# Expert SwiGLU blocks turned in pairs, eleven weight slots and three split buffers

## The edit

The experts' blocks are turned two at a time: at each even block n, between its halves, TensorE turns blocks n-2 and n-1 into one bank, and ScalarE and VectorE split both in one instruction each. The down projection runs two blocks behind gate and up, and the units of the stream are laid out in that order. Block numbers run on over the experts. The split buffers go from four to three pairs, with splits still made three units ahead; the raw slots go from eight to eleven, six of them before the experts. On ScalarE and VectorE the split of the next weight unit now stands ahead of the split of the turned blocks, where it stood behind it. The next expert's tokens are turned and copied two blocks later, four chunks at a time. `y_sb` moves into scratch memory, and the zeroing of the token rows starts later.

```diff
-RING_PRE = 3
-RING = 8
-SPLIT = 4
+MOE_BLOCKS = EXPERTS * FB
+TURNS = MOE_BLOCKS // 2 + 1
+TOKENS_TURN = 8
+RING_PRE = 6
+RING = 11
+SPLIT = 3
...
+def moe_gate_up_unit(j, half):
+    return (3 * j - 2 if j >= 2 else 2 * j) + half
+
+def moe_down_unit(j):
+    return 3 * j + (6, 4, 2)[max(j - (MOE_BLOCKS - 3), 0)]
...
+        def turned_at(n):
+            j = n % MOE_BLOCKS
+            return () if j < 2 else (n - 2, n - 1) if j % 2 == 0 else (n - 1,) if j == MOE_BLOCKS - 1 else ()
...
 ScalarE
-                for b in range(2, FB if last else FB + 2):
-                    n = FB * e + b
-                    hid_moe(n - 1)
-                    split_behind(expert_unit(n, "gate_up", 0), last)
...
-                    silu_moe(n)
-                    split_behind(expert_unit(n, "gate_up", 1), last)
...
-                    split_behind(expert_unit(n - 1, "down"), last)
+                for n in range(n0, n0 + MOE_BLOCKS):
+                    split_behind(expert_unit(n, "gate_up", 0))
+                    if turned_at(n):
+                        hid_moe(turned_at(n))
...
+                    split_behind(expert_unit(n, "gate_up", 1))
+                    silu_moe(n)
+                    if not last and b > TOKENS_TURN:
+                        tokens_out(e + 1, range(4 * (b - TOKENS_TURN - 1), 4 * (b - TOKENS_TURN)))
+                    if n >= n0 + 2:
+                        split_behind(expert_unit(n - 2, "down"))
 VectorE
-                    hid_lo_moe(n - 1)
-                    split_behind(expert_unit(n, "gate_up", 0), last)
...
-                    hid_moe(n)
-                    split_behind(expert_unit(n, "gate_up", 1), last)
...
-                    split_behind(expert_unit(n - 1, "down"), last)
+                    split_behind(expert_unit(n, "gate_up", 0))
+                    if turned_at(n):
+                        hid_lo_moe(turned_at(n))
...
+                    split_behind(expert_unit(n, "gate_up", 1))
+                    hid_moe(n)
...
+                    if n >= n0 + 2:
+                        split_behind(expert_unit(n - 2, "down"))
 TensorE
-                    gate_up(n, 0)
-                    turn_hid(n - 1)
-                    gate_up(n, 1)
-                    down(n - 1)
-                    if b == 6 and not last:
-                        turn_tokens(e + 1)
+                    gate_up(n, 0)
+                    if turned_at(n):
+                        turn_hid(turned_at(n))
...
+                    gate_up(n, 1)
+                    if n >= n0 + 2:
+                        down(n - 2)
+                    if b == TOKENS_TURN and not last:
+                        turn_tokens(e + 1)
```

More of the change, by code:

```diff
@@ L99 @@
 ROUTE_EXP, ROUTE_CHOSEN, ROUTE_STEPS, ROW_STEPS = 6, 11, 19, 37
-COMBINES = (4, 5, 6, 7)
+COMBINES = (6, 7, 8, 9)
 CONSTS = 5 * P + LOG + 4 * HD + 6 * EXPERTS
@@ L129, in expert_unit, with turned_with, turn_count @@
 def expert_unit(n, what, half=0):
-    second, n = divmod(n, EXPERTS * FB)
-    at = gate_up_unit(n, half) if what == "gate_up" else down_unit(n, EXPERTS * FB)
+    second, n = divmod(n, MOE_BLOCKS)
+    at = moe_gate_up_unit(n, half) if what == "gate_up" else moe_down_unit(n)
     return second * MOE_UNITS + at
+def moe_gate_up_unit(j, half):
+    return (3 * j - 2 if j >= 2 else 2 * j) + half
+def moe_down_unit(j):
+    return 3 * j + (6, 4, 2)[max(j - (MOE_BLOCKS - 3), 0)]
+def turned_with(n):
+    first = n - n % 2
+    return (n,) if first % MOE_BLOCKS == MOE_BLOCKS - 2 else (first, first + 1)
+def turn_count(n):
+    second, j = divmod(n, MOE_BLOCKS)
+    return FB + TURNS * second + (j // 2 + 1 if j < MOE_BLOCKS - 2 else j - MOE_BLOCKS // 2 + 2)
 def rows_of(e):
@@ L187, in trunk @@
         cst = sb("cst", [P, CONSTS])
-        y_sb = sb("y_sb", [P, D])
         rows = sb("rows", [P, 256])
@@ L217, in trunk @@
         probT = scratch[:, 4 * LOG:6 * LOG].rearrange("p (b n) -> p b n", b=2)
+        y_sb = scratch[:, D:2 * D]
         silu = scratch[:, 0:512].rearrange("p (b n) -> p b n", b=2)
@@ L391, in moe_used, with hid_bank, hid_moe_ps, hid_moe_hi @@
             eng.wait_ge(used, PRE + m + 1)
+        def turned_at(n):
+            j = n % MOE_BLOCKS
+            return () if j < 2 else (n - 2, n - 1) if j % 2 == 0 else (n - 1,) if j == MOE_BLOCKS - 1 else ()
+        def hid_bank(blocks):
+            return 5 if blocks[0] % MOE_BLOCKS == MOE_BLOCKS - 1 else 4
+        def hid_moe_ps(blocks):
+            return ps[:, hid_bank(blocks), 0:256 * len(blocks)].rearrange("p (b c n) -> p b c n", c=2, n=P)
+        def hid_moe_hi(blocks):
+            return hid_hi[:, blocks[0] % 2:blocks[-1] % 2 + 1, :, 0:P]
+        def hid_moe_lo(blocks):
+            return hid_lo[:, blocks[0] % 2:blocks[-1] % 2 + 1, :, 0:P]
         def units_of(b):
@@ L438, in _ @@
                 load(u)
-                i = u - DENSE_U
+                i = u - DENSE_U - 8
                 if i == 0:
@@ L442, in _ @@
                 if 0 <= i < 2 * EXPERTS:
-                    sp.dma_start(xs[i * P:(i + 1) * P, :], y_sb[:, :]).then_inc(xs_zeroed, 16)
+                    sp.dma_start(xs[i * P:(i + 1) * P, :], y_sb).then_inc(xs_zeroed, 16)
             for m in range(RING):
@@ L681, in _ @@
             blocks(B_KV)
+            act.wait_ge(xs_zeroed, 16 * 2 * EXPERTS)
             attention(1)
@@ L698, in hi_moe, with tokens_out @@
                 nc.scalar.activation(w_hi[:, (PRE + m) % SPLIT, :], raw_at(s, UNIT), ACT.Copy).then_inc(hi_made, 1)
-            def tokens_out(e, buf):
-                for c in range(KC):
+            def tokens_out(e, chunks=range(KC)):
+                first = e % 2 * P
+                for c in chunks:
                     if c % 4 == 0:
-                        act.wait_ge(gathered, (2 * e + c // 4 + 1))
-                    nc.scalar.activation(x_hi[:, c, buf * P:(buf + 1) * P],
+                        act.wait_ge(gathered, 2 * e + c // 4 + 1)
+                    nc.scalar.activation(x_hi[:, c, first:first + P],
                                          ps[:, 6 + c // 4, (c % 4) * P:(c % 4 + 1) * P], ACT.Copy,
@@ L710, in silu_moe @@
                 moe_used(act, expert_unit(n, "gate_up", 1))
-                act.wait_ge(hid_done, (T * FB + n - 1))
+                act.wait_ge(hid_done, T * FB + n - 1)
                 nc.scalar.activation(silu[:, n % 2, :], ps[:, 2 + n % 2, 0:256], ACT.Silu).then_inc(silu_done, 1)
[L714 to L720, removed]
@@ L722, in split_behind, with hid_moe @@
-            def split_behind(m, last):
-                if not last or m + AHEAD < MOE_UNITS * (m // MOE_UNITS + 1):
-                    hi_moe(m + AHEAD)
-            def expert(e, last):
-                for b in range(2, FB if last else FB + 2):
-                    n = FB * e + b
-                    hid_moe(n - 1)
-                    split_behind(expert_unit(n, "gate_up", 0), last)
[L733 to L738, removed]
-                    silu_moe(n)
-                    split_behind(expert_unit(n, "gate_up", 1), last)
-                    if b == FB:
-                        y_rows_out(e)
-                    split_behind(expert_unit(n - 1, "down"), last)
-                if last:
-                    hid_moe(FB * e + FB - 1)
-                    y_out_of_psum(e)
+            def hid_moe(blocks):
+                n = blocks[-1]
+                act.wait_ge(hid_turned, turn_count(n))
+                if n >= 2:
+                    moe_used(act, expert_unit(n - 2, "down"))
+                nc.scalar.activation(hid_moe_hi(blocks), hid_moe_ps(blocks), ACT.Copy).then_inc(hid_hi_made, 1)
@@ L748, in y_rows_out, with split_behind, pick_out @@
+            def split_behind(m):
+                if m // MOE_UNITS == (m + AHEAD) // MOE_UNITS:
+                    hi_moe(m + AHEAD)
+            def pick_out(e):
+                act.wait_ge(block_turned, TURNED + e // EXPERTS + 1)
+                nc.scalar.activation(pickT[:, :], ps[:, 5, 0:256], ACT.Copy)
+                nc.scalar.activation(slot_gate, ps[:, 5, 256:257], ACT.Copy).then_inc(turned_out, 1)
             def y_rows_out(e):
@@ L769, in experts @@
                         hi_moe(m)
[L770 to L781, removed]
+                tokens_out(e0)
+                for n in range(n0, n0 + MOE_BLOCKS):
+                    e, b = divmod(n, FB)
+                    last = e == e0 + EXPERTS - 1
+                    split_behind(expert_unit(n, "gate_up", 0))
+                    if turned_at(n):
+                        hid_moe(turned_at(n))
+                    if last and b == PICKS_TURN + 1:
+                        pick_out(e)
+                    if e > e0 and b == 2:
+                        y_rows_out(e - 1)
+                    split_behind(expert_unit(n, "gate_up", 1))
[4 more added lines that the diff above has]
+                        split_behind(expert_unit(n - 2, "down"))
+                hid_moe((n,))
+                y_out_of_psum(e)
             experts(0)
```

(138 more changed lines are left out.)

## What the kernel has to compute

```python
def swiglu(x, w_gate_up, w_down):
    gu = x @ w_gate_up
    g, u = jnp.split(gu, 2, axis=-1)
    return (jax.nn.silu(g) * u) @ w_down

def moe_swiglu(x, w_router, w_gate_up, w_down):
    logits = (x @ w_router).astype(jnp.float32)
    top_vals, top_idx = lax.top_k(logits, TOP_K)
    gates = jax.nn.softmax(top_vals, axis=-1)
    combine = jnp.sum(jax.nn.one_hot(top_idx, N_EXPERTS, dtype=jnp.float32)
                      * gates[..., None], axis=-2).astype(x.dtype)
    out = jnp.zeros_like(x)
    for e in range(N_EXPERTS):
        out = out + combine[..., e:e + 1] * swiglu(x, w_gate_up[e], w_down[e])
    return out
```

## Baseline

| | before |
|---|---|
| median of 3 runs | 1309.73 us (1307.93 to 1310.88) |
| profiled execution, its own time | 1310.47 us |
| its span in the profile | 1308.6 us |
| TensorE busy | 1240.7 us (95%) |
| VectorE busy | 953.0 us (73%) |
| ScalarE busy | 836.9 us (64%) |
| TensorE's share of the chain that ended last | 83% |
| DMA, mean over the span | 284 GB/s |

### Profiler output for the unedited kernel

How to read it: one execution, slowest core, us unless ns; L and a number is a source line. 1 busy time by engine, 2 the same in 40 slices (tenths; PEclk the granted TensorE clock), 3 DMA queues, 4 the chain that set the end, 5 groups by cost and what they waited for, 6 DMA issues and landing times.

```text
span 1308.6 us, 16447 instructions
## 1 busy us (share of the span) xinstructions
PE 1240.7 (95%) x5838; PEld 1019.1 (78%) x5838; DVE 953.0 (73%) x1133; ACT 836.9 (64%) x950; POOL 235.3 (18%) x117
## 2 busy tenths in 40 slices
PE   7999999999999898969999999999999999999994
PEld 6787788888787776757887887888878888888883
DVE  5696644333453556868889889889888988898894
ACT  5436654444467545747777777777777777777772
POOL 5571246555344110020000000000000000000100
PEclk9999999999999998989999999999999999999997
DMA  7443469655425107897999999999999999999971
GB/s 261 156 161 113 138 243 315 207 182 189 157 101 203 55 33 322 321 403 289 391 376 354 404 376 345 408 369 359 406 351 383 397 352 378 376 365 370 411 293 50
DMA packets 54958, 371.81 MB, mean 284 GB/s; under 512 B 6480, under 2 KB 6752, under 8 KB 12512
## 3 DMA queue, kind: packets, MB, share of 16 engines
q1 hardware_dynamic: 51680, 359.21, 72.4%
q0 software_dynamic: 3168, 11.54, 2.2%
q10 hardware_dynamic: 32, 0.02, 0.0%
HBM read 355.52 MB, written 15.20 MB: 283 GB/s over the span
## 4 chain that ended last, share of the span: by engine, by line
PE 83%; DVE 8%; ACT 4%; DMA 3%; issue 2%; POOL 0%; DVEq 0%; SPq 0%; ACTq 0%; POOLq 0%
PE ps L1363 26%; PE ps L1365 25%; PE ps L1364 25%; DVE w_lo L1086 3%; PE ps L1649 1%; ACT w_hi L698 1%; DMA xs<-xhat,row_at 1%; DVE x_lo L1148 1%; DVE scratch L969 1%; ACT scratch L624 1%; DVE x_lo L825 1%; DMA xhat<-xs 1%; PE ps L1482 1%; PE ps L1626 1%; PE ps L1445 1%
## 5 line engine op out<-in xcount | busy, mean ns | idle before, releaser
L1086 DVE TENSOR_TENSOR w_lo<-raw,w_hi 128x2048 fp32r<-128x2048 f32 x261 | 591.2, 2289 | 80.1 <-ACT w_hi L698 73.0
L698 ACT ACTIVATE w_hi<-raw 128x2048 fp32r<-128x2048 f32 x261 | 490.4, 1913 | 0.0
L1363 PE MATMUL ps<-w_hi,x_hi 128*128 128x512 f32 x1152 | 460.2, 400 | 6.5 <-DVE w_lo L1086 5.5
L1365 PE MATMUL ps<-w_hi,x_lo 128*128 128x512 f32 x1152 | 450.2, 391 | 0.0
L1364 PE MATMUL ps<-w_lo,x_hi 128*128 128x512 f32 x1152 | 449.4, 390 | 0.0
L1363 PEld LDWEIGHTS ps<-w_hi,x_hi 128*128 128x128 f32 x1152 | 216.7, 188 | 50.6 <-DVE w_lo L1086 7.1
L1365 PEld LDWEIGHTS ps<-w_hi,x_lo 128*128 128x128 f32 x1152 | 216.4, 188 | 46.0
L1364 PEld LDWEIGHTS ps<-w_lo,x_hi 128*128 128x128 f32 x1152 | 216.9, 188 | 41.6
L1261 POOL TENSOR_TENSOR w_lo<-raw,w_hi 128x640 fp32r<-128x640 f32 (+2 forms) x70 | 173.4, 2480 | 261.8 <-ACT w_hi L482 261.7
L798 DVE TENSOR_TENSOR w_lo<-raw,w_hi 128x1408 fp32r<-128x1408 f32 (+3 forms) x73 | 137.0, 1885 | 113.6 <-ACT w_hi L482 113.5
L1363 PE MATMUL ps<-w_hi,hid_hi 128*128 128x512 f32 x440 | 172.6, 392 | 1.8 <-DVE hid_lo L1161 1.8
(11 more groups left out here) (195 smaller groups left out, 796.6 us busy)
## 6 DMA issues: line engine op xcount, KB each, us to landing
raw<-moe_stream SPq DMA_DIRECT2D x264, 1024.0 KB, 7.1
raw<-pre_stream SPq DMA_DIRECT2D x67, 1024.0 KB, 4.9
xs<-y_sb SPq DMA_DIRECT2D x16, 512.0 KB, 9.3
xhat<-xs POOLq DMA_DIRECT2D x7, 512.0 KB, 11.5
ys<-y_sb POOLq DMA_DIRECT2D x7, 512.0 KB, 8.6
h<-x SPq DMA_DIRECT2D x1, 1024.0 KB, 5.1
out<-xhat SPq DMA_DIRECT2D x2, 512.0 KB, 2.7
cst<-consts SPq DMA_DIRECT2D x1, 600.0 KB, 9.7
```

The costliest lines, as they stand in the source:

```text
L698: nc.scalar.activation(w_hi[:, (PRE + m) % SPLIT, :], raw_at(s, UNIT), ACT.Copy).then_inc(hi_made, 1)
L1086: nc.vector.tensor_tensor(w_lo[:, i, :], raw_at(s, UNIT), w_hi[:, i, :].bitcast(F32), ALU.subtract).then_inc(lo_made_dve, 1)
L1363: pe.matmul(dst, xh, wh, start=first, stop=False)
L1365: return pe.matmul(dst, xl, wh, start=False, stop=last)
```

## A guess before measuring

The prediction took TensorE as the bound in the expert stage, busy 99.22 us of 100. From 1309.7 us it added 86 (wait) and 10 (token copies), took off 5 (turns) and 4 (ring): 1397 us, range 1372 to 1424.

## Timing with the edit

Change in run time: +9.9%.

| | before | after |
|---|---|---|
| median | 1308.99 us (1307.93 to 1310.88, 4 runs) | 1440.65 us (1432.57 to 1443.83, 4 runs) |
| ratio to before | | 1.0995, 95% interval 1.0947 to 1.1042 |
| span in the profile | 1308.6 us | 1438.0 us |
| TensorE busy | 1240.7 us (95%) | 1300.4 us (90%) |
| mean granted clock of TensorE | 0.987 | 0.951 |

A forecast was written before the change was run, and what follows sets the result against it.

The forecast's parts named there:

- The wait of 2.0 us in each pair, 86 us: Experts' down projection after the turn: TensorE stands still 2.0 us for the hidden residue, in 43 pairs, adding 86 us.
- the estimate of 0.7 us: VectorE in each even block: making the pair's hidden residue, twice 256 columns wide, was estimated to take 0.7 us.
- Half of the turns gone, 5 us: Expert stage on TensorE: turning in pairs gives back about 0.1 us for each of 43 pairs, some 5 us.
- The deeper ring, 4 us: Ahead of the experts: the deeper ring of raw slots touches TensorE's waits only there and saves 4 us.
- Token copies in a tight loop, 10 us: Between experts: 8 token copies on each engine lie in the tight loop, adding seven times about 1.5 us, 10 us.

## Review

### Why the prediction was wrong, though the wait was as predicted

**The main cause.** The change made 1309 us into 1441 us because TensorE stands idle 42 times, about 1.8 us each and 77.5 us in all, for the low part of the turned blocks (before: 1.8 us in all). VectorE makes it only behind a weight split, and with three split buffers that split cannot begin before the unit three earlier is used. Behind 31 of the 42 waits the granted clock then falls to 0.50 for some 3.4 us. Both conditions are needed for the wait. With the old order on ScalarE and VectorE alone put back the kernel took 1306.3 us, with no such wait; with four split buffers and eight slots put back and the new order kept, 1287.8 us. Buffers and slots were not put back apart, but no wait of ScalarE for a split in the experts ended with a load.

**The wait of 2.0 us in each pair, 86 us: right.** An ordinary pair with the clock up took 18.9 us against 16.81 with four buffers, 2.09 more. Of the 42 periods from the first pair's turn on, 41 hold this wait, which makes 86 us; the first took 1.9 us more for a wait of another kind, 88 us together. The 682 ns of the double-width residue met the estimate of 0.7 us.

**The clock behind the wait: the step that failed.** The prediction let TensorE restart at full speed and had no term for a slower clock. The profile shows 3.39 us at a granted clock of 0.50 behind an idle time of 1.81 us, and a pair of 20.51 us instead of 18.89: 1.62 us more in 30 pairs, 49 us. That this is the idle time's doing was shown by filling it: with eight unread matmuls in each wait of the first seven experts the down projection started no earlier, the clock stayed at 1.00 there and the kernel took 1393.0 us, 48 less. The Trainium skill (TensorE: Matmul & The Clock Gate, section Part 1: The HAM clock gate) says that the throttled state is the default and activity releases it, with 1.2 and 2.4 GHz as the two levels. This case agrees: its stretches have granted clocks of 0.50 and 1.00, and matmuls put into the wait kept it at 1.00. The profile before already had cases to read (columns: stretch, length, busy us and instructions of TensorE, its weight loads, VectorE, ScalarE, GpSimd, then granted clock, DMA share, GB/s). One is a wait of 9.85 us for token rows, with a granted clock of 0.70 in the 5.13 us behind it. The other, ahead of the routing, is nearly as short as the forecast wait: 2.28 us idle, and behind it 3.40 us at 0.50.

```profile
574.99:584.84 9.85, 0.01 (x1) 0.01 (x1) 4.03 (x2) 1.30 (x1) 1.14 (x2) 0.64 1.01 426
584.84:589.97 5.13, 5.13 (x21) 4.43 (x22) 0.00 (x0) 0.00 (x0) 0.00 (x0) 0.70 0.98 400
499.77:502.05 2.28, 0.00 (x1) 0.03 (x1) 1.66 (x4) 2.28 (x7) 0.00 (x0) 1.00 1.00 420
502.60:506.00 3.40, 3.40 (x18) 2.07 (x17) 1.82 (x7) 2.10 (x5) 0.00 (x0) 0.50 1.02 424
```

**Half of the turns gone, 5 us: wrong, it is nothing.** Four transposes took 0.67 - 0.23 = 0.44 us, two took 0.23; a pair without a wait took 16.81 us against 2 x 8.41 = 16.82 before. The cost goes with the transposes, 0.11 us each in TensorE's order of starts, and not with the turns. The Trainium skill (TensorE: Matmul & The Clock Gate, section Part 4: PE-mode transpose) has about 275 ns as the duration of a 128x128 bf16 transpose in one kernel's context; the transposes here, in float32, have a median of 272 ns.

**The deeper ring, 4 us: wrong.** The products that gather the first expert's tokens started at 515.0 us instead of 511.3. The first pair was turned at 538.5 us, at 537.7 with three buffers and the old order, and at 533.4 with four buffers and eight slots. Three buffers with eleven slots lost some 5 us up to there; which of the two does it was not tried.

**Token copies in a tight loop, 10 us: too large.** Against the kernel with four buffers and eight slots the 42 pairs took 140.1 us longer; waits (88) and clock (49) leave 3 to 4 us for them.

**What was not in the sum: a gain of 21 us.** The prediction had no term for turning the tokens two blocks later. Before, TensorE waited 9.85 us for the second expert's token rows, and the block with that wait took 20.83 us where those of later experts took 9.3. With that one move alone the kernel before took 1299.5 us against 1310.1 beside it. The other half of the 21 us is read from traces and not shown by a run: 22 blocks of two experts took 189.5 us before and 186.9 with pairs, four buffers and tokens copied four chunks at a time, which makes about 9 us for seven hand-overs between experts. Of these, 5.5 us are seven waits of TensorE for a weight unit's low part behind the eight copies in a row, which are absent with four at a time. This gain stood against the misses: the prediction is only 44 us off because of it, and would have been 65 us off without it, which is luck.

**The sum again**, by spans, against the changed kernel with four buffers (1287.3 us): 88 for the wait, 49 for the clock, 4 in token pairs, 5 up to the first pair, 5.5 behind the last (the 42nd wait and its low clock lie there) makes 151 us; measured 1438.0 - 1287.3 = 150.7.

### What to carry to other kernels

When a buffer is taken from a pipeline that in-order engines fill, follow each engine's list of work once more: an item that was harmless ahead of an urgent one, because its buffer was long free, now holds the urgent one back. Put the item whose consumer comes first ahead, or keep the buffer; here either removed the wait. They were not worth the same: the order alone gave 1306.3 us, about the time before, and four buffers with eight slots 1287.8 us. Price a new TensorE wait with the clock behind it as well as its length, and look in the trace before for a wait that already shows this.

### What the runs showed of the hardware that was not expected

TensorE's clock fell to half behind idle times of 1.8 us, but not always. Two waits of the changed kernel, with 1.81 us idle ahead of 909.64 and 1.80 us ahead of 726.03, end differently: behind the first comes a stretch at 0.50, behind the second the clock stays at 1.00 (the timeline, then the stretches, of the changed kernel):

```profile
726.03 0.50 PE L1384 MATMUL ps<-w_hi,hid_hi 128*128 128x512 f32 x1 [1.80 <-DVE hid_lo L1195]
```

```profile
910.21:913.60 3.39, 3.39 (x9) 2.63 (x8) 2.29 (x2) 0.00 (x0) 0.00 (x0) 0.50 1.04 375
726.10:731.00 4.90, 4.90 (x22) 4.06 (x23) 3.66 (x6) 3.30 (x7) 0.00 (x0) 1.00 0.80 262
```

Of 42 such waits 31 were followed by the low clock. The wait of 2.28 us ahead of the routing shows the same: 0.50 behind it in the kernel before, 1.00 behind it in the one with four buffers and eight slots. Behind the eight waits of 0.8 us in the experts of the kernel before the clock was 1.00 each time. What tells the kinds apart was not tried.
